# A two-layer hybrid encoder on eight cores: the second layer's modulation, the sample tile and the query chunks change places

## The chip, the cores and the metric

The kernel runs on the 8 cores of one Trainium2 chip, every core with its own part of the batch and no traffic between cores. A core has TensorE (PE), VectorE (DVE), ScalarE (ACT), GpSimd (POOL) and SyncE (SP), each with its own instruction stream; streams wait for each other on semaphores. DMAs are issued from POOL's stream (those that cast f32 to bf16) and from SP's. The metric is device time in microseconds of the slowest core.

## The reference

Each of two layers computes, for prompts of 2048 tokens and for short samples of 16 tokens:

```
mod = silu(c) @ w_ada + b_ada                  # shift, scale, gate, twice: 6 x 1024 values
h = rms_norm(x, norm_mix) * (1 + sc1) + sh1
proj = h @ w_in                                # z, conv channels, dt, q, k, v
y_ssd = ssd_mixer(...)                         # causal conv (width 4), silu, Mamba-2 scan in chunks, gate, norm
q, k = rms_norm(q), rms_norm(k)
o = banded attention with sinks and ALiBi      # 8 q heads, 2 kv heads, window 128
x = x + g1 * (concat(y_ssd, o) @ w_out)
h = rms_norm(x, norm_ffn) * (1 + sc2) + sh2
up = causal depthwise conv (width 3) of h @ w_up        # 2 x 2816 columns
x = x + g2 * ((silu(gate) * u) @ w_down)
```

A core has two prompts and four samples. States and caches go out as well: the scan's state, the last conv inputs, keys and values.

## The kernel before

**Tiles and jobs.** Tokens lie in the free dimension, channels in the partitions. A pass takes 512 tokens of both prompts; there are four passes and two layers, so 16 main jobs `(pass, layer, prompt)` in the order of `mains`. The four samples form one tile of 64 tokens, which joins the last pass as job `(3, layer, 2)`. Weights are streamed anew for each job: input weights `WIN` (8 slices, once a stage), output weights and up-projection weights through the four buffers `WU`, down-projection weights through the four buffers `WD`.

**One order for all engines.** `walk` writes out the order of parts once, and each engine runs through it with its own functions (`pe_up`, `ac_up`, `dv_up`, `po_up` and so on). So an engine executes strictly in `walk`'s order, and a part that it does not own is skipped. In `mixer`, the main job j is mixed while the MLP of the job before, g, is interleaved: 22 up-projections (`up`, each 16 matmuls of 128x512) and 16 down-projections (`dn`, 11 matmuls).

**The order in a mixer.** `begin`, `vd` (v and dt columns, L502), `dt1`; the statistics of g's second norm (`nst`, L489) and its eight chunks (`nap`, DVE L1042 and ACT L818) in two portions around `tri`, `acs`, `sel`, the small decay computations (L543, L1130, L557). Between them and after them the conv channels: `xb` c projects chunk c (L513) and convolves chunk c-1 (L525, then ACT L846, Silu). Seven up-projections follow among them, the others go between and behind the four z chunks (`z`, L534, Silu at L853). Then all six steps of `qk`: chunks 0 to 3 are queries, 4 is the key. Step q projects chunk q (L567), ACT squares it (L879), and the sum over channels of chunk q-1 (L575) goes through Ln (L885) and Exp (L888) on ACT and the product on DVE (L1159). Then four blocks of 128 tokens: `r` (POOL, L1507, two products into the single buffer `RB`), `e` (scan scores, transposes, decay matmuls L599 that read `RB`), `mt`, `s` (attention scores), `m`, `o`, `y4`, `l`, with one down-projection after each of four steps.

**POOL's order.** `up` f issues the weights of f+3 and multiplies the products of f-1 into `ACTT`; `upend` does the last product and issues the eight pieces of output weights (L1445). `r` of block 0 comes after it.

**After the mixer.** `wout` has the eight output projections (`wo`, L750), the squares for both norms on POOL, the first norm of the next job and the conv's diagonal weights `DGX` (`dgx`, L1481). The output projection's chunk d adds into x on DVE (L1280).

**Modulation.** `mod` n takes 256 columns of `w_ada` (`WU` buffers n % 3, 16 matmuls of 6 columns, L479). Numbers 0 to 23 are layer 0, 24 to 47 layer 1. Eight stand ahead of everything, with one slice of `WIN` issued beside each; the other 40 lie between the parts of the first mixer, two or three at a time. Then `wo` of job 0 can start, whose weights are issued after number 47.

**Samples.** Job `(3, l, 2)` comes after the output projection of `(3, l, 1)`, the second norm and the first norm of the samples; its parts run one after another, six down-projections of g between the later ones. Its MLP goes with that of `(3, l, 1)`: each `up` has 16 more matmuls of 64 columns into one bank, `B_UPS` (L772), after its large ones, and DVE copies that bank's last columns to `CFS` (L1321) before it is free.

## Time and profile before

| what | value |
|---|---|
| median of 3 runs (lowest, highest) | 4074.02 us (4056.15, 4511.95) |
| time of the profiled execution | 4047.54 us |
| its span on the slowest core, core 7 | 4045.6 us |
| spans of the eight cores | 4013.3 to 4045.6 us |
| PE, DVE, ACT, POOL busy | 85%, 56%, 47%, 44% of the span |
| instructions | 62570 |
| HBM read, written | 761.38 MB, 20.84 MB |

A busy row gives the time that an engine executes instructions; the remaining time it waits, and a trace row names in brackets how long it idled before the instruction and which engine's instruction, by line, released it. Line numbers are those of the kernel above. TensorE's matmuls of 512 columns take 216 ns each at the clock of 2.4 GHz and 427 ns at 1.2 GHz. An engine's share over the whole span says little here, since the start, the plain jobs, the two sample stages and the tail have different limits.

### The profile page before, as it was taken

To read this page: it belongs to the slowest core of one execution; us is meant where nothing else is said; L and a number is where in the kernel's file an instruction comes from. 1 tells how busy PE (TensorE), PEld (TensorE's weight loads), DVE (VectorE), ACT (ScalarE), POOL (GpSimd) and SP (SyncE) were. 2 spreads that over 40 slices of the span, in tenths; PEclk is the share of its full clock that TensorE was granted. 3 is DMA by queue.
4 is the path that set the end of the run, shared out by engine and by line. 5 is a ranking of instruction groups with operands and counts; after the bars stand their busy time and mean duration, and the time that the engine had idled before them with its cause. 6 is when DMAs were issued, how large, how long until landed. Compare 5 with 4: busy or idle time off the path is not lost.

```text
span 4045.6 us, 62570 instructions; the slowest of 8 cores (4013.3 to 4045.6 us)
## 1 busy us (share of the span) xinstructions
PE 3439.2 (85%) x18172; PEld 1533.3 (38%) x18172; DVE 2264.4 (56%) x4005; ACT 1882.1 (47%) x3901; POOL 1791.5 (44%) x2215
## 2 busy tenths in 40 slices
PE   0648999998999899998999999988999768899677
PEld 0223344443434344443434343433434334343333
DVE  1135656565656566564656565655656438666375
ACT  0215545453636455553636464544546336455342
POOL 3134545444354445453553544454545334345332
PEclk9758999999999999999999999999999879999799
DMA  9894756467656755476656664585656255455365
GB/s 149 94 120 81 123 91 105 79 111 146 105 107 114 121 90 95 79 125 122 114 111 104 109 114 80 92 141 104 114 105 115 41 104 95 68 89 92 50 107 101
DMA packets 206943, 415.39 MB, mean 103 GB/s; under 512 B 33680, under 2 KB 86800, under 8 KB 206608
## 3 DMA queue, kind: packets, MB, share of 16 engines
q0 software_dynamic: 174560, 370.03, 57.3%
q1 hardware_dynamic: 32056, 41.37, 3.4%
q8 instruction: 161, 2.64, 0.3%
q14 instruction: 166, 1.36, 0.1%
HBM read 761.38 MB, written 20.84 MB: 193 GB/s over the span
## 4 chain that ended last, share of the span: by engine, by line
PE 64%; DMA 9%; DVE 9%; ACT 8%; issue 7%; POOL 2%; ACTq 0%; DVEq 0%; SPq 0%; POOLq 0%
PE pp L764 27%; PE pp L791 12%; PE pp L750 5%; DMA WU<-wada 4%; DMA WD<-wdn 4%; PE pp L513 3%; PE pp L534 3%; PE pp L525 2%; PE pp L712 2%; DVE SMP L1328 2%; PE pp L629 1%; PE pp L631 1%; PE pp L567 1%; DVE TMPF L1042 1%; DVE R L1249 1%
## 5 line engine op out<-in xcount | busy, mean ns | idle before, releaser
L764 PE MATMUL pp<-HTB,WU 128*128 128x512 bf16 x5632 | 1241.6, 380 | 3.6 <-DVE HTB L1036 3.6
L764 PEld LDWEIGHTS pp<-HTB,WU 128*128 128x128 bf16 x5632 | 549.2, 98 | 661.6 <-issue 7.7
L791 PE MATMUL pp<-ACTT,WD 128*128 128x512 bf16 x2816 | 680.0, 392 | 43.8 <-DMA WD<-wdn 39.9
L1301 DVE SCALAR_TENSOR_TENSOR R<-pp,VEC,R 128x511 f32<-128x511 f32 x480 | 358.4, 747 | 339.9 <-ACT FH L964 339.9
L960 ACT ACTIVATE R<-pp,VEC 128x512 f32<-128x512 f32 x480 | 373.5, 778 | 272.7 <-PE pp L764 257.3
L1545 POOL TENSOR_TENSOR ACTT<-R 128x512 bf16<-128x512 f32 x240 | 303.1, 1263 | 425.4 <-ACT R L985 341.2
L791 PEld LDWEIGHTS pp<-ACTT,WD 128*128 128x128 bf16 x2816 | 271.4, 100 | 391.8 <-issue 113.6
L1306 DVE SCALAR_TENSOR_TENSOR R<-pp,VEC,R 128x510 f32<-128x510 f32 x480 | 337.0, 744 | 25.3 <-DVE R L1301 0.5
L927 ACT ACTIVATE XBCh<-pp 128x512 f32<-128x512 f32 (+1 forms) x66 | 39.0, 591 | 525.6 <-PE pp L713 525.6
L1528 POOL TENSOR_TENSOR TMPF<-TMPF,SZ 128x512 f32<-128x512 f32 (+1 forms) x66 | 83.3, 1262 | 451.4 <-DVE TMPF L1226 451.4
L1350 DVE SCALAR_TENSOR_TENSOR XT<-pp,MOD,XT 128x512 f32<-128x512 f32 x128 | 96.0, 750 | 321.9 <-PE pp L791 321.7
L1429 POOL DMA_DIRECT2D WU<-wup x352 | 207.9, 591 | 149.7 <-PE pp L764 74.0
L750 PE MATMUL pp<-HTB,WU 128*128 128x512 bf16 (+1 forms) x1152 | 246.6, 376 | 23.3 <-ACT HTB L947 20.3
L513 PE MATMUL pp<-HTB,WIN 128*128 128x512 bf16 (+1 forms) x864 | 223.0, 411 | 23.2 <-DVE DTR L1089 23.2
L960 ACT ACTIVATE ACC<-pp,VEC 128x512 f32<-128x512 f32 x224 | 174.3, 778 | 111.2 <-PE pp L764 101.8
L1301 DVE SCALAR_TENSOR_TENSOR ACC<-pp,VEC,ACC 128x511 f32<-128x511 f32 x224 | 167.0, 746 | 94.5 <-ACT FH L964 94.5
L818 ACT ACTIVATE HTB<-TMPF,MOD 128x512 bf16<-128x512 f32 x256 | 174.5, 721 | 95.3 <-DVE TMPF L1042 93.8
L1507 POOL TENSOR_TENSOR RB<-TRIB,ADTH 128x1024 bf16<-128x1024 bf16 x64 | 123.9, 1935 | 196.6 <-PE pp L599 196.6
L1436 POOL DMA_DIRECT2D WD<-wdn x256 | 145.6, 572 | 115.3 <-PE pp L791 47.2
L1042 DVE SCALAR_TENSOR_TENSOR TMPF<-pp,MOD,XT 128x512 f32<-128x512 f32 x256 | 177.8, 743 | 24.2 <-ACT pp L808 22.0
L1545 POOL TENSOR_TENSOR ACTT<-ACC 128x512 bf16<-128x512 f32 x112 | 141.5, 1263 | 112.4 <-ACT ACC L985 71.8
L1565 POOL TENSOR_TENSOR R<-R,HC 128x4 f32<-128x4 f32 x180 | 35.9, 200 | 345.2 <-DVE R L1301 340.2
(251 smaller groups left out, 5305.4 us busy)
## 6 DMA issues: line engine op xcount, KB each, us to landing
WU<-wup POOLq DMA_DIRECT2D x352, 512.0 KB, 5.9
WD<-wdn POOLq DMA_DIRECT2D x256, 352.0 KB, 6.4
WIN<-win POOLq DMA_DIRECT2D x64, 514.0 KB, 15.4
WU<-wout POOLq DMA_DIRECT2D x128, 256.0 KB, 7.8
WU<-wada POOLq DMA_DIRECT2D x48, 512.0 KB, 10.3
XT<-xT SPq DMA_DIRECT2D x64, 256.0 KB, 5.2
yT<-XT SPq DMA_DIRECT2D x64, 256.0 KB, 3.5
NG<-tv SPq DMA_DIRECT2D x8, 256.0 KB, 3.6
```

Of the source, the lines that this page charges most:

```text
L513: mm = e.matmul(BK[bank][:, :t.NT], lhsT=WIN[:, k, c * 128:(c + 1) * 128], rhs=HTB[:, k, cs], start=k == 0, stop=k == 7)
L750: mm = e.matmul(BK[bank][:, :t.NT], lhsT=w[:, m * 128:(m + 1) * 128], rhs=HTB[:, m, t.c0:t.c0 + t.NT], start=m == 0, stop=m == 7)
L764: mm = e.matmul(BK[bank][:, :], lhsT=WU[f % 4][:, k, u * 128:(u + 1) * 128], rhs=HTB[:, k, t.c0:t.c0 + 512], start=k == 0, stop=k == 7)
L791: mm = e.matmul(BK[bank][:, :t.NT], lhsT=WD[n % NWD][:, fi, :], rhs=src[:, hf * 11 + fi, :], start=hf == 0 and fi == 0, stop=hf == 1 and f ...
L818: e.activation(out=HTB[:, k, t.c0:t.c0 + t.NT], in_=TMPF[k % 3][:, :t.NT], func=AF.Identity, bias=MOD[:, j[1], (kind - 1) * 24 + k, t.seq: ...
L960: e.activation(out=ACC[f % 3][:, u, :], in_=BK[bank], func=AF.Identity, scale=VEC[:, l, col:col + 1], bias=VEC[:, l, 226 + u * 22 + f:227 ...
L1042: e.scalar_tensor_tensor(out=TMPF[k % 3][:, :t.NT], in0=BK[B_N][:, :t.NT], scalar=MOD[:, l, base + 8 + k, t.seq:t.seq + 1], in1=XT[:, k, t ...
L1301: e.scalar_tensor_tensor(out=acc[:, u, 1:512], in0=src[:, u, 0:511], scalar=VEC[:, l, col + 1:col + 2], in1=acc[:, u, 1:512], op0=ALU.mult ...
L1306: e.scalar_tensor_tensor(out=acc[:, u, 2:512], in0=src[:, u, 0:510], scalar=VEC[:, l, col:col + 1], in1=acc[:, u, 2:512], op0=ALU.mult, op ...
L1429: e.dma_start(out=WU[f % 4][:], in_=wup_d[g[1], :, f]).then_inc(*dma("wu%d" % (f % 4), (g, f)))
L1436: e.dma_start(out=WD[n % NWD][:], in_=wdn_d[g[1], :, n % 2, n // 2]).then_inc(*dma("wd%d" % (n % NWD), (g, n)))
L1545: e.tensor_tensor(out=ACTT[:, f, :], in0=ACC[f % 3][:, 0, :], in1=ACC[f % 3][:, 1, :], op=ALU.mult).then_inc(*pool("act", (g, f)))
```

## The change

- **Modulation.** Only layer 0's 24 pieces stay at the start, in four `WU` buffers instead of three; 8 go ahead, 16 into the first mixer, one or two at a time. `w_ada` of layer 0 is laid out so that a piece is one run of 8 KB per partition. Layer 1 becomes 48 half pieces of 128 columns (`mod1`), with two buffers `MODW` in memory that samples use later, and go between the down-projections of the first job's MLP (16) and the second's (32). `WIN`'s first slices are issued after the eighth piece, and the second prompt's x after the first norm's statistics.
- **Samples.** Job `(3, l, 2)` now comes ahead of the mixer of `(3, l, 0)`, inside its `mixer`, with up-projections of g between its parts; its output projection goes beside that of `(3, l, 0)`, and its MLP with that job's. The sample matmuls of an up-projection stand among the large ones, so `B_UPS` must be free at its first matmul. The sample's `MT`, `PT`, `XDT`, `XW` have their own memory.
- **Queries.** The conv chunks no longer start among the norm's chunks. After the norm come the six steps of `qk` with one up-projection after each of the first four, then the halo copy, then the conv chunks, then z. `qk`'s Ln and Exp write to `QT`, which lies in the conv's buffer; so the halo copy into it (`halo`) waits for the key, and the conv's copy on ACT waits for the halo. Of the up-projections 4 go to the queries, 4 to the conv, 4, 4 and 6 behind z chunks 0, 1, 2.
- `load_win` waits for the conv and z chunks instead of the queries. The down-projection ahead of a first block's scores moves behind its `m`.

The core of the diff:

```diff
@@ walk @@
-            todo = iter(range(8, 48))
+            todo = iter(range(8, 24))
+            todo1 = iter(range(48))
...
+            def downs_of(g):
+                share = {0: 16, 1: 32}.get(mains.index(g), 0)
+                for n in range(16):
+                    p["dn"](e, g, n)
+                    for _ in range(share * n // 16, share * (n + 1) // 16):
+                        p["mod1"](e, next(todo1))
+                    yield n
...
+            def samples(j, t, ups):
+                p["begin"](e, j, t)
+                p["vd"](e, j, t)
+                p["dt1"](e, j, t)
+                take(ups, 1)
+                p["tri"](e, j, t)
+                p["acs"](e, j, t)
+                take(ups, 1)
+                p["sel"](e, j, t)
+                for q in range(6):
+                    p["qk"](e, j, t, q)
+                take(ups, 1)
+                p["halo"](e, j, t)
+                take(ups, 1)
+                for c in range(7):
+                    p["xb"](e, j, t, c)
+                    if c % 3 == 2:
+                        take(ups, 1)
+                p["z"](e, j, t, 0)
+                p["r"](e, j, t, 0)
+                take(ups, 1)
+                for part in ("e", "mt", "s", "m", "o", "y4", "l"):
+                    p[part](e, j, t, 0)
+                    if part != "mt":
+                        take(ups, 1)
+                p["end"](e, j, t)
+                take(ups, 1)
...
+                if (3, j[1], 0) == j:
+                    js = (3, j[1], 2)
+                    ts = tile[js]
+                    p["nsq"](e, js, ts, 1, 0)
+                    take(n2, 40)
+                    p["nst"](e, js, ts, 1)
+                    p["nap"](e, js, ts, 1, 0)
+                    for k in range(8):
+                        p["dgx"](e, js, ts, k)
+                    samples(js, ts, ups)
                 p["begin"](e, j, t)
                 p["vd"](e, j, t)
                 p["dt1"](e, j, t)
                 take(n2, 1)
-                p["xb"](e, j, t, 0)
                 p["tri"](e, j, t)
                 take(n2, 4)
                 p["acs"](e, j, t)
-                p["xb"](e, j, t, 1)
                 p["sel"](e, j, t)
                 take(n2, 40)
-                for c in range(2, 6):
+                for q in range(6):
+                    p["qk"](e, j, t, q)
+                    if q < 4:
+                        take(ups, 1)
+                p["halo"](e, j, t)
+                for c in range(6):
                     p["xb"](e, j, t, c)
-                    between(ups, (0, 2, 2, 3)[c - 2])
+                    if c > 1:
+                        take(ups, 1)
                 p["xb"](e, j, t, 6)
                 for b in range(t.nb):
                     p["z"](e, j, t, b)
-                    between(ups, 3)
-                between(ups, 22)
-                for q in range(6):
-                    p["qk"](e, j, t, q)
+                    take(ups, (4, 4, 22, 0)[b] if g is not None else 2)
                 p["r"](e, j, t, 0)
@@ pe_up @@
                 for r_ in room(bank):
                     e.wait_ge(*r_)
+                if len(mlp_tiles(g)) > 1 and u:
+                    for r_ in room(B_UPS):
+                        e.wait_ge(*r_)
                 for k in range(8):
+                    if len(mlp_tiles(g)) > 1:
+                        ms = e.matmul(BK[B_UPS][:, u * 64:(u + 1) * 64], lhsT=WU[f % 4][:, k, u * 128:(u + 1) * 128],
+                                      rhs=HTB[:, k, 1024:1088], start=k == 0, stop=k == 7)
...
-            if len(mlp_tiles(g)) > 1:
-                for r_ in room(B_UPS):
-                    e.wait_ge(*r_)
...
@@ dv_halo @@
+        def dv_halo(e, j, t):
+            e.wait_ge(*on("kt", j))
...
@@ po_mod, po_mod1 @@
-            if n < 8:
-                e.dma_start(out=WIN[:, n, :], in_=win_d[0, :, n, :]).then_inc(*dma("win%d" % n, (0, 0)))
-            if n + 3 < 48:
+            if n + 4 < 24:
                 e.wait_ge(*on("modp", n))
-                load_mod(e, n + 3)
-            if n == 47:
+                load_mod(e, n + 4)
+            if n == 7:
+                for k in range(8):
+                    e.dma_start(out=WIN[:, k, :], in_=win_d[0, :, k, :]).then_inc(*dma("win%d" % k, (0, 0)))
+            if n == 23:
                 for d in range(8):
                     load_wo(e, mains[0], d)
+                for m in range(2):
+                    load_mod1(e, m)
...
+        def po_mod1(e, n):
+            if n + 2 < 48:
+                e.wait_ge(*on("modp1", n))
+                load_mod1(e, n + 2)
```

## Rows read from the trace of the kernel before

**Rows 1.** The page, its first line: span and instructions.

```profile
span 4045.6 us, 62570 instructions; the slowest of 8 cores (4013.3 to 4045.6 us)
```

**Rows 2.** Chain of work that ended last: start us, us, what.

```profile
1429.63 12.10 PE pp L750 x56
1648.46 12.10 PE pp L750 x56
...
3206.33 15.83 PE pp L750 x64
...
3556.03 12.10 PE pp L750 x56
3771.63 16.48 PE pp L750 x64
```

**Rows 3.** Waits of TensorE: total us, times, longest us.

```profile
PE pp L479 <- DMA WU<-wada: 131.2, 30, 12.2
...
PE pp L791 <- DMA WD<-wdn: 39.9, 19, 6.5
```

**Rows 4.** Timeline of TensorE, first 330 us: start, duration, instruction, idle before.

```profile
102.89 3.87 PE L502 MATMUL pp<-WIN,HTB 128*128 128x136 bf16 x32 [9.25 <-ACT HTB L818]
...
206.71 0.34 PE L586 MATMUL pp<-R 64*128 64x128 bf16 x2 [0.89 <-ACT TMPF L885]
...
289.14 0.26 PE L586 MATMUL pp<-R 64*128 64x128 bf16 x1 [0.74 <-DVE HTB L1257]
...
304.75 0.26 PE L586 MATMUL pp<-R 64*128 64x128 bf16 x1 [1.26 <-DVE HTB L1257]
...
322.65 3.45 PE L750 MATMUL pp<-HTB,WU 128*128 128x512 bf16 x8 [1.14 <-ACT HTB L947]
```

**Rows 5.** Windows: stretch, length, busy of PE, PEld, DVE, ACT, POOL, clock, DMA.

```profile
1429.00:1648.00 219.00, 204.46 (x987) 89.18 (x986) 132.32 (x213) 112.69 (x226) 105.14 (x131) 0.98 0.55 90
```

**Rows 6.** DMA view, 222 to 283 us, modulation pieces on their way.

```profile
DMA packets 17774, 9.01 MB, mean 148 GB/s; under 512 B 273, under 2 KB 17767, under 8 KB 17771
```

**Rows 7.** DMA view, 480 to 505 us, WIN and WD on their way.

```profile
DMA packets 1291, 3.96 MB, mean 159 GB/s; under 512 B 144, under 2 KB 144, under 8 KB 1289
```

**Rows 8.** The page, DMA issues: count, KB each, us to landing.

```profile
WU<-wup POOLq DMA_DIRECT2D x352, 512.0 KB, 5.9
```

**Rows 9.** Timeline of all engines, start of a plain mixer, 1640 to 1690.

```profile
1660.44 2.68 PE L502 MATMUL pp<-WIN,HTB 128*128 128x136 bf16 x32
...
1676.18 3.60 PE L513 MATMUL pp<-HTB,WIN 128*128 128x512 bf16 x8
...
1678.98 2.70 ACT L818 ACTIVATE HTB<-TMPF,MOD 128x512 bf16<-128x512 f32 x4 [1.05 <-DVE TMPF L1042]
...
1683.70 6.64 PE L764 MATMUL pp<-HTB,WU 128*128 128x512 bf16 x30
```

**Rows 10.** Timeline of all engines, last up-projections to first decay block.

```profile
1549.78 0.78 ACT L960 ACTIVATE ACC<-pp,VEC 128x512 f32<-128x512 f32 x1 [0.90 <-POOL ACTT L1545]
...
1554.65 3.62 PE L567 MATMUL pp<-HTB,WIN 128*128 128x512 bf16 x16
...
1559.68 4.30 POOL L1445 DMA_DIRECT2D WU<-wout  x8
...
1561.45 0.63 ACT L888 ACTIVATE TMPF<-TMPF 128x512 f32<-128x512 f32 x1
...
1565.79 1.96 POOL L1507 TENSOR_TENSOR RB<-TRIB,ADTL 128x1024 bf16<-128x1024 bf16 x1
...
1570.20 0.59 PE L599 MATMUL pp<-RB,LSTR 128*128 128x512 bf16 x2
```

**Rows 11.** Groups by line, ScalarE's table loads: those at L846.

```profile
L846 ACT ACT_TABLE_LOAD x36 | 46.2, 1283 | 3.0 <-PE pp L525 2.5
```

**Rows 12.** Timeline, up-projections with samples, 3939 to 3952.

```profile
3945.10 0.17 DVE L1321 COPY CFS<-pp 128x16 f32<-128x16 f32 x1
...
3945.41 0.63 PE L772 MATMUL pp<-HTB,WU 128*128 128x64 bf16 x16 [1.68 <-DVE CFS L1321]
```

More of the change, by code:

```diff
@@ L243, in build @@
         mains = [j for j, t in jobs if not t.sample]
+        stage_first = {j[:2]: j for j, t in reversed(jobs)}
         job_before = {jobs[n][0]: jobs[n - 1] for n in range(1, len(jobs))}
@@ L249, in mlp_tiles @@
         def mlp_tiles(g):
[L251 removed]
+            return [tile[g]] + ([tile[3, g[1], 2]] if g[0] == 3 and g[2] == 0 else [])
         def norm_job(g):
@@ L289, in conv_banks @@
         def conv_banks(j):
[L290 removed]
+            return (6,) if j[0] == 3 and j[2] == 1 else (6, 7)
         def walk(p, e):
[L294 to L318 removed]
+            todo = iter(range(8, 24))
@@ new lines, in walk, with take, norm2, ups_of @@
+            todo1 = iter(range(48))
+            def take(parts_, n):
+                for _ in itertools.islice(parts_, n):
+                    pass
+            def norm2(g):
+                for t in mlp_tiles(g):
+                    j = g[:2] + (t.idx,)
+                    if t.sample:
+                        p["nsq"](e, j, t, 2, 0)
+                    yield p["nst"](e, j, t, 2)
+                    for k in range(8):
+                        yield p["nap"](e, j, t, 2, k)
+            def ups_of(g):
+                for f in range(22):
+                    p["up"](e, g, f)
+                    if f == 21:
+                        p["upend"](e, g)
+                    yield f
@@ new lines, in mixer @@
+            def mixer(j, t, g):
+                n2, ups, downs = (norm2(g), ups_of(g), downs_of(g)) if g is not None else (iter(()), mods(40), iter(()))
+                if (3, j[1], 0) == j:
[8 more added lines that the diff above has]
+                    samples(js, ts, ups)
@@ L832, in ac_xb @@
             if c == 0:
-                e.wait_ge(*on("halo" if t.sample else "mbeg", j))
+                e.wait_ge(*on("halo", j))
             if c < 6:
@@ L1080, in dv_begin @@
             e.memset(FEN[:], 0.0).then_inc(*dve("mbeg", j))
+        def dv_halo(e, j, t):
+            e.wait_ge(*on("kt", j))
+            if t.sample:
+                return
+            if t.first:
+                e.memset(XBCh[:, :, 0:3], 0.0).then_inc(*dve("halo", j))
+            else:
+                e.tensor_copy(out=XBCh[:, :, 0:3], in_=CH[j[1]][t.idx][:]).then_inc(*dve("halo", j))
         def dv_vd(e, j, t):
@@ L1499, in po_r @@
                 e.wait_ge(*on("adtl", j))
-                if j == (3, 0, 2):
-                    for k in range(8):
-                        load_win(e, 3, 1, k)
             if x:
@@ L1580, in po_dn @@
             j = mains[mains.index(g) + 1]
-            if n < 8 and j[0] < 3 and j[2] == 1:
+            if n < 8 and j[2] == 1 and j != mains[-1]:
                 load_win(e, *stages[stages.index(j[:2]) + 1], n)
         def prog_pool(e):
-            for n in range(3):
+            for n in range(4):
                 load_mod(e, n)
```

297 lines of the change are left out of this document (126 added, 171 removed).

## The prediction

> **What bounds the kernel now.** I read the page first, then the chain of work that ended last, then TensorE's waits, then the order of instructions in three places. The span of the profiled execution is 4045.6 us [rows 1]. The chain shows the rhythm: each of the 16 main jobs ends in an output projection (L750), and from one to the next a plain job takes 1648.46 - 1429.63 = 218.8 us [rows 2]. Two places are longer. From 3206.33 to 3556.03 is 349.7 us, 131 more than a plain job, and from 3771.63 to the end is 274 us, where I count some 151 for a tail without samples (output projection 14, norm 14, 22 up-projections of 16 matmuls at 216 ns 76, 16 down-projections 38, waits and the last store 9). So the sample tile costs 131 + 123 = 254 us [rows 2]. The start is the third place: TensorE waits 131.2 us for modulation weights [rows 3], and the first output projection comes only at 322.65 [rows 4]. Within a plain job TensorE is the bound with few waits: it is busy 204.46 us of a stretch of 219 [rows 5], and of the 14 idle ones 4.8 lie around the query chunks. So what counts in a plain job is what TensorE finds to do next in its own order.
>
> **The change, part by part.**
>
> *1. Modulation at the start.* Layer 0's 24 pieces stay in front, layer 1's leave it. Before the first v/dt chunk twelve pieces of 512 KB, the eight slices of WIN (514 KB) and the first half of x (8 x 256 KB) must have been asked for, with the second half of x beginning: 12.6 MB and a little. The modulation stretch ran at 148 GB/s [rows 6], long rows at 159 [rows 7]; that gives about 85 us and, with the start, a first chunk at 90 instead of 102.9. WIN now stands behind all of them, so no more is won there. To the first decay block the old kernel needed 206.71 - 102.89 = 103.8 us, waiting for pieces; the remaining 12 pieces need 42 us of DMA after the first four are used, and the matmuls partly run at the half clock, so I take 70 (60 to 85). Then eight output-weight issues (4.30) and two RB products of 1.96 stand on POOL before the first decay block, 10 us in all. The four blocks cost 15.6 each (304.75 - 289.14) and 17.9 from the last to the projection: 64.7 [rows 4]. New first projection: 90 + 70 + 10 + 65 = 235, a gain of 88 (70 to 105).
>
> *2. Layer 1's 48 half pieces* go into the down-projections of the first two jobs, 16 and 32. In the first, WIN (514 KB), WD (352) and a half piece (256) share one slot: 1122 KB at 159 GB/s are 7.1 us against 4.5 us of work a slot for eight slots, 21 us, of which 8 were waited before already (WD's waits are 39.9 us in all [rows 3]): +13. In the second, two pieces a slot with two buffers: the next pair is asked for only when TensorE has used the last. Bytes alone give 864 KB or 5.4 us a slot, +15; a round trip by the up-projection weights (0.6 us to issue each, 5.9 to land [rows 8]) gives some 7.5, +48. The trip is nearest, since POOL stands at each piece; I take +42. With 5 us of matmuls the part costs +60 (30 to 90).
>
> *3. Queries moved, plain jobs.* Three places.
> (a) Up to the first up-projection. Before: 1683.70 - 1660.44 = 23.3 us, with four in-projection chunks and three conv chunks done on the way (9.5 us at 216 ns). The norm's last four chunks wait for the decay chain, which waits for ScalarE's conv chunk and its two table loads; without that chunk the last norm chunk ends 3.5 to 5 us sooner, at 17.9 us in (now 1678.98 + 2.70 [rows 9]). But TensorE has one query chunk to do in that time, so 7.8 us of work is put off: 17.9 + 7.8 - 23.3 = +2.4. The clock adds to it: after the 3.8 us of idling at 1675.76 eight matmuls took 3.60 us against 1.73, the 1.2 GHz level [rows 9]. I take +3.
> (b) Queries among four up-projections. A query chunk needs Square, Ln and Exp on ScalarE (about 0.6 each), an up-projection two centres (0.8 with the copy) and a Silu (like the others) [rows 10]. Silu and Ln/Exp have different tables; a load is 1.28 us; now there are four per mixer, two of them at L846, 36 in the 18 mixers [rows 11]. Each pair needs two: 4.1 + 2.6 = 6.7 us of ScalarE against 5.4 of TensorE (3.45 + 1.73 + 0.22). Followed through, TensorE is 3 to 4 us ahead at the fifth chunk; it must then wait for Square, load, Ln, Exp, the key product, and the halo, which now waits for the key because QT lies in XBCh. The idling is about 8 us, plus 1.5 for the clock, against 3.5 before (part of 14.02 us from 1554.65 to the last query sum): +6. Below, no new idling: -3.5; above, +10.
> (c) The first decay block. In the old kernel POOL works for 13.1 us after the last up-projection ends at 1554.65: last products, eight issues of 4.30 us, then RB until 1567.75. The query chunks covered it, the decay matmul came at 1570.20 [rows 10]. Nothing in POOL's order is changed, but TensorE now has one z chunk (1.73) and 0.9 of transposes there: 13.1 - 2.6 = 10.5 us idle, against 1.2 before. The scores also lose the down-projection ahead of them (0.8). +10 (9 to 12).
> Sum of a plain job: +19 (8 to 25). There are 11 such jobs: +209.
>
> *4. Samples moved.* Their chain of some 105 us now holds 14 up-projections (48 us): output and norm first, 14 us with nothing beside them, then the state load, then single chunks with ScalarE switching tables at most steps. That leaves +57, and 4 for their output projection: +61 in (3,l,0)'s mixer. This mixer has all z chunks behind its up-projections and loses little in (c).
> In the next mixer the up-projections carry samples. Before, their own 16 matmuls stood behind the 16 large ones, and the wait for the copy out of the single bank was 1.68 us, once per 5.7 us [rows 12]. Now each step needs that bank at its first matmul, and the copy comes only after the centre, four taps and a few small ones. What is late next is the whole up-projection: 3.46 + 0.46 + 3.4 = 7.4 us a step. Some of it is filled by other chunks: I get +78 against the old plain mixer, and up to +130 if the clock stays at the lower level. Down-projections +6. Per layer 145, twice 290, less the 254 of now: about +36; with a part of the clock's cost +65 (0 to +140).
>
> *Sum:* 4045.6 - 88 + 60 + 65 + 209 = 4292 us. This profiled run lies 27 us under the median of 4074.0 (4047.5 against it), so for a median I write 4310.
>
> **The rule of the skill.** The load rows (1283 ns) are followed by their activations within 0.1 us, and no drain shows [rows 11]. The Trainium skill, page "ScalarE: Activation LUTs", section "What ACT_TABLE_LOAD costs", puts a switch at about 2.66 us, the load and 1.38 us of drain, and advises to do all of one set before changing. By its figure six switches among the queries would add 8.3 us a mixer, some 125 in all, an estimate from that page.
>
> **The rivals.**
> *A. Not slower.* TensorE finds no new idle place in the plain job: ScalarE keeps ahead and RB is ready. Then a job loses the query idling, 4.8 us: 15 x -5 = -75, and 4045.6 - 88 + 60 + 65 - 75 = 4008, or 4030 as a median. For it: ScalarE is busy 112.69 of 219 us [rows 5], so it has room on the whole. Against it: POOL's 13.1 us are in the rows and have no cover. It decides at about +7 us a job: below, the whole stays within 2% of before.
> *B. Samples hidden.* If the sample steps cost only their matmuls and the old pace of ups, part 4 is -130 in place of +65: 4095, about 4120 as a median, within 2%. Against it stands the single bank.
> *C. Half pieces starve.* If a pair takes a landing of 10 to 15 us as WD does in full queues, part 2 is +150: 4382, about 4400.
> *D. Switches as long as the page's.* As a mechanism: ScalarE would be 8.3 us later at the fifth query chunk in each of 15 mixers, 125 us, 4417, about 4440. Rows [rows 11] speak against it. It is what the page of the Trainium skill named above would mean here.
>
> **How the numbers follow.** My forecast, 4160 to 4380 as its own range, gets 0.63; A 0.12, B 0.12, C 0.09, D 0.04. The predicted time is that of the first, 4310. The range 4100 to 4420 takes in the lower ends of (b) and of part 4, B, and C; it leaves out most of A and D. Two per cent of the median are 81 us, about what a measurement of this kernel can tell from no change: slower is above 4155. From the forecast, C and D I put 0.76 there, B and half of A make 0.15 the same, and 0.09 is left for faster, where part 3 gains and part 4 does not lose.
>
> **What would show it.** In the profile after: the first L750 near 235; in plain jobs a wait of TensorE of 9 to 11 us for RB before the first decay matmul; a wait of 3 to 6 us on the last query sum; some 130 table loads instead of 72; period near 238; up-projections with samples at 7 us or more; waits on the half pieces in the third job. Wrong it would be if RB shows no wait, or if the period stays under 225.

## The result and the profile after

The changed kernel takes 4487.5 us (median of four, 4444.0 to 4695.4), against 4183.3 us of the kernel before beside it (median of four, 4056.2 to 4512.0). Some executions run with one die at a lower clock; they are in these medians, but not in the ratio, 1.0948, 95% interval 1.0824 to 1.1073, nor in any time below, and traces are read on cores with the usual clock. The change makes this kernel 9.5% slower. The profiled execution took 4457.1 us, where the forecast's sum stood at 4292 for the span and 4310 for a median, with a range up to 4420.

The page of the changed kernel, its first line, the busy time of each engine, and the granted clock of TensorE in 40 slices:

```profile
span 4455.4 us, 62814 instructions; the slowest of 8 cores (4416.9 to 4455.4 us)
...
PE 3593.0 (81%) x18172; PEld 1566.5 (35%) x18172; DVE 2249.3 (50%) x4005; ACT 1971.7 (44%) x3975; POOL 1769.7 (40%) x2223
...
PEclk9698998989999999989999999998898798898897
```

The span grew by 410 us. The chain of work that ended last, in order of time, the output projections (L768 now), gives the rhythm as [rows 2] did:

```profile
218.01 3.57 PE pp L768 x8
...
770.75 3.57 PE pp L768 x8
...
1513.76 12.10 PE pp L768 x56
1753.06 12.10 PE pp L768 x56
...
3290.84 13.75 PE pp L768 x112
...
3944.27 13.73 PE pp L768 x112
...
4283.01 12.26 PE pp L768 x56
```

From 1513.76 to 1753.06 a job takes 239.3 us; jobs alternate with WIN loads and without, so the mean is the better figure. The windows view from the third job's projection to the twelfth's, nine periods (columns: stretch, length, busy of PE, PEld, DVE, ACT, POOL, granted clock, DMA share, GB/s), of the kernel before:

```profile
756.90:2761.04 2004.14, 1839.43 (x8857) 800.83 (x8858) 1181.18 (x1886) 1015.63 (x2032) 954.62 (x1167) 0.98 0.63 109
```

and of the changed one:

```profile
770.75:2980.77 2210.02, 1892.39 (x8858) 813.40 (x8859) 1183.91 (x1886) 1060.13 (x2068) 951.83 (x1164) 0.92 0.58 99
```

A period grew from 222.7 to 245.6 us, by 22.9. TensorE's instructions are the same 8858; it idles 17.0 us more a period and is busy 5.9 us more, at a clock of 0.92 instead of 0.98. With that the growth of the span divides, each part beside its forecast:

| part | forecast | measured | from |
|---|---|---|---|
| first output projection | -88 | -105 | 218.01 for 322.65 |
| half pieces, jobs 2 and 3 | +60 | +73 | periods 259.7 and 293.0, less those of before and 2 x 22.9 |
| 11 plain jobs | +209 | +252 | 22.9 each, forecast 19 |
| last four jobs, samples, tail | +65 | +190 | 1474.6 us behind 2980.77 for 1284.5 behind 2761.04 |
| sum | +246 | +410 | |

These are the slowest cores. Cores of one execution differ, in the period of a plain job by up to 1.7 us and in the first projection by up to 22.6 (300.0 to 322.7 in the kernel before). The means of cores 4 to 7 of the changed kernel against the eight of the kernel before are -94 for the first projection, +73 for the half pieces, +23.1 for a plain job and +163 behind the twelfth projection. The last is smaller than in the table because core 1 has a slower tail (see the end).

TensorE's waits, of the changed kernel (total us, times, longest us):

```profile
PE pp L617 <- POOL RB L1554: 155.4, 16, 10.9
PE pp L786 <- DVE CFS L1358: 96.7, 34, 3.7
PE pp L593 <- ACT XBCh L903: 71.2, 18, 5.9
...
PE pp L809 <- DMA WD<-wdn: 38.4, 21, 5.5
...
PE pp L498 <- DMA SMP<-wada: 22.8, 11, 5.8
```

The 131.2 us for modulation weights of [rows 3] are gone; the row of the layer 0 pieces has 18.6 left, and the half pieces have the last row above. The first three rows are the foreseen ones: the first decay matmul behind RB, the query sums behind ScalarE, and the small up-projection matmuls (L786) behind the copy out of the samples' one bank. Two of them are larger and not new: in the kernel before the bank's copy had 51.2 us in 30 waits (L772) and the query sums 28.7 in 35 (L575). Timeline of all engines, last up-projection to the first decay matmul, where [rows 10] stood:

```profile
1901.06 4.30 POOL L1491 DMA_DIRECT2D WU<-wout  x8
...
1905.31 1.97 POOL L1554 TENSOR_TENSOR RB<-TRIB,ADTH 128x1024 bf16<-128x1024 bf16 x1
1907.16 1.96 POOL L1554 TENSOR_TENSOR RB<-TRIB,ADTL 128x1024 bf16<-128x1024 bf16 x1
...
1909.37 1.86 PE L617 MATMUL pp<-RB,LSTR 128*128 128x512 bf16 x4 [10.91 <-POOL RB L1554]
```

And the end of the query chunks, same view:

```profile
1803.92 1.28 ACT L1002 ACT_TABLE_LOAD   x1
...
1805.21 0.63 ACT L1002 ACTIVATE ACC<-ACC 128x512 f32<-128x512 f32 x1
...
1807.08 1.28 ACT L903 ACT_TABLE_LOAD   x1
1808.37 0.60 ACT L903 ACTIVATE XBCh<-pp 128x512 f32<-128x512 f32 x1
...
1809.12 0.59 PE L593 MATMUL pp<-XBCh,BLK 128*128 128x512 bf16 x1 [4.81 <-ACT XBCh L903]
```

### The profile page after: what moved, and what is told of

Its sections match the earlier page's. It is cut to its first block, busy times and chain, and to the rows that moved or that the text cites. A ratio compares the mean times of both kernels' runs of the same rounds, so it can differ in the third digit from the quotient of the medians.

```text
span 4455.4 us, 62814 instructions; the slowest of 8 cores (4416.9 to 4455.4 us)
## 1 busy us (share of the span) xinstructions
PE 3593.0 (81%) x18172; PEld 1566.5 (35%) x18172; DVE 2249.3 (50%) x4005; ACT 1971.7 (44%) x3975; POOL 1769.7 (40%) x2223
## 4 chain that ended last, share of the span: by engine, by line
PE 62%; DVE 9%; issue 9%; DMA 8%; ACT 8%; POOL 4%; DVEq 0%; ACTq 0%; POOLq 0%; SPq 0%
PE pp L788 27%; PE pp L809 11%; PE pp L531 4%; PE pp L768 4%; DMA WD<-wdn 3%; PE pp L585 2%; PE pp L543 2%; PE pp L647 2%; PE pp L649 2%; POOL RB L1554 2%; DVE TMPF L1070 1%; PE pp L552 1%; PE pp L730 1%; DMA SMP<-wada 1%; DVE R L1343 1%
## 5 line engine op out<-in xcount | busy, mean ns | idle before, releaser
L788 PE MATMUL pp<-HTB,WU 128*128 128x512 bf16 x5632 | 1360.9, 397 | 29.4 <-ACT HTB L836 24.4
L788 PEld LDWEIGHTS pp<-HTB,WU 128*128 128x128 bf16 x5632 | 569.6, 102 | 760.2 <-issue 187.3
L809 PE MATMUL pp<-ACTT,WD 128*128 128x512 bf16 x2816 | 705.0, 404 | 42.5 <-DMA WD<-wdn 38.4
L768 PE MATMUL pp<-HTB,WU 128*128 128x512 bf16 (+1 forms) x1152 | 240.0, 369 | 18.3 <-ACT HTB L964 18.3
L1575 POOL TENSOR_TENSOR TMPF<-TMPF,SZ 128x512 f32<-128x512 f32 (+1 forms) x66 | 83.5, 1265 | 419.8 <-DVE TMPF L1263 419.8
L786 PE MATMUL pp<-HTB,WU 128*128 128x64 bf16 x704 | 148.3, 211 | 107.9 <-DVE CFS L1358 96.7
L1237 DVE TENSOR_TENSOR R<-R,GSB 128x512 bf16<-128x512 bf16 x128 | 135.9, 1101 | 151.0 <-ACT R L917 150.7
L617 PE MATMUL pp<-RB,LSTR 128*128 128x512 bf16 (+1 forms) x264 | 83.9, 450 | 155.4 <-POOL RB L1554 155.4
## 6 DMA issues: line engine op xcount, KB each, us to landing
WIN<-win POOLq DMA_DIRECT2D x64, 514.0 KB, 16.9
```

What stands on the lines that cost most here:

```text
L768: mm = e.matmul(BK[bank][:, :t.NT], lhsT=w[:, m * 128:(m + 1) * 128], rhs=HTB[:, m, t.c0:t.c0 + t.NT], start=m == 0, stop=m == 7)
L786: ms = e.matmul(BK[B_UPS][:, u * 64:(u + 1) * 64], lhsT=WU[f % 4][:, k, u * 128:(u + 1) * 128], rhs=HTB[:, k, 1024:1088], start=k == 0, st ...
L788: mm = e.matmul(BK[bank][:, :], lhsT=WU[f % 4][:, k, u * 128:(u + 1) * 128], rhs=HTB[:, k, t.c0:t.c0 + 512], start=k == 0, stop=k == 7)
L809: mm = e.matmul(BK[bank][:, :t.NT], lhsT=WD[n % NWD][:, fi, :], rhs=src[:, hf * 11 + fi, :], start=hf == 0 and fi == 0, stop=hf == 1 and f ...
```

## Where a plain job lost its 22.9 us

I cut the timeline of TensorE in nine plain jobs at the output projection, the first up-projection, the end of the last one, the first decay matmul and the next output projection, and took means. Kernels of the experiments below stand beside the two (us, one core of each; over the eight cores of the changed kernel the blocks take 81.0 to 83.4 and the period 244.1 to 245.8):

| stretch | before | changed | RB early | queries back | no switches | queries at the norm |
|---|---|---|---|---|---|---|
| to the first up-projection | 40.7 | 34.9 | 35.1 | 40.0 | 34.6 | 55.2 |
| up-projections | 89.1 | 114.1 | 114.7 | 89.1 | 108.7 | 90.0 |
| to the first decay matmul | 15.4 | 13.2 | 2.1 | 15.4 | 13.2 | 2.1 |
| four blocks, to the projection | 77.6 | 83.3 | 84.9 | 79.6 | 83.5 | 86.1 |
| period | 222.7 | 245.6 | 236.8 | 224.0 | 240.0 | 233.4 |

Work was moved between the stretches, so it has to be taken off. The first stretch gave up four in-projection and three conv chunks and took a query chunk, 7.8 us at 216 ns; it is 5.8 shorter: +2.0, forecast (a) +3. The second took those 9.5 us and 7.9 of queries and gave up a z chunk, 1.7: 15.7, and it is 25.0 longer: +9.3. The third gave up 9.7 us of queries and took 1.7: -8.0, and it is 2.2 shorter: +5.8. The last two are 15.1 together, forecast (b) and (c) +16. What the forecast had not is the fourth row, +5.7 in the blocks (+5.1 in the means of eight cores).

## The experiments

**1. RB earlier.**

```diff
                 p["xb"](e, j, t, 6)
+                p["r"](e, j, t, 0)
                 for b in range(t.nb):
                     p["z"](e, j, t, b)
                     take(ups, (4, 4, 22, 0)[b] if g is not None else 2)
-                p["r"](e, j, t, 0)
```

> Only the first block's decay rows (RB, built on GpSimd) are moved in every mixer's order: ahead of the z chunks instead of behind them, so they stand ahead of the 18 later up-projections' products. Theory (the plain job's loss is (c), TensorE idle 10 us before the first decay matmul because RB comes behind the products and the output-weight issues): the wait L617 <- RB (155.4 us, 16 times) goes to under 20 us, the period of a plain job falls from 246 to about 236, and the whole from 4457 to about 4310. Rival (the decay matmul then waits for something else that ends just as late, such as the state, the last up-projections' products, or the loss is the lower granted clock in itself): the RB row goes but the period stays at 243 or more, and the whole above 4420.

Measured 4336 to 4359 us, ratio to the kernel before 1.0736 (1.0707 to 1.0766). Its windows view over the nine periods, and its waits of the decay and score matmuls:

```profile
764.58:2896.03 2131.45, 1871.95 (x8685) 813.05 (x8858) 1171.12 (x1886) 1059.37 (x2068) 949.10 (x1164) 0.94 0.59 103
```

```profile
PE pp L647 <- ACT R L917: 32.6, 16, 2.6
...
PE pp L617 <- ACT SZ L871: 18.2, 13, 1.8
```

The RB row is gone and the period is 236.8, as the theory had it; the whole is 26 to 49 us longer than the 4310 that it gave. The third stretch wins 11.1 us, the blocks give 1.6 back (the scores' wait was 20.2 us in all, now 32.6), and the period falls by 8.8 (from 245.1 to 237.1 in the means of eight cores). So this loss comes from one part's place in GpSimd's order.

**2. Queries back** behind the up-projections. With them the conv chunks go back among the norm's chunks, and Ln and Exp of the main tiles write to `TMPF` again, so that the halo copy no longer waits for the key. Everything else is as changed.

```diff
                 take(n2, 1)
+                p["halo"](e, j, t)
+                p["xb"](e, j, t, 0)
                 p["tri"](e, j, t)
...
-                for q in range(6):
-                    p["qk"](e, j, t, q)
-                    if q < 4:
-                        take(ups, 1)
...
                 for b in range(t.nb):
                     p["z"](e, j, t, b)
-                    take(ups, (4, 4, 22, 0)[b] if g is not None else 2)
+                    take(ups, 3)
+                take(ups, 22 if g is not None else 3)
+                for q in range(6):
+                    p["qk"](e, j, t, q)
```

> The main tiles' query chunks stand at their old place again (behind all up-projections and z chunks), and the conv chunks among the norm's, with the old buffers for the square roots; start, half pieces and samples stay as changed. Theory (part 3 of the prediction, +22.9 us measured for each of 15 mixers with up-projections): a plain period of 219 to 224 instead of 246, and the whole near 4457 - 13 x 23 = 4160, or down to 4110 if the mixers of the sample stages gain as much. Rival (part of the longer period comes from the later product and output-weight order or from the moved sample handling, not from the queries' place): the plain period stays above 232 and the whole above 4250.

Measured 4155.0 and 4161.6 us. Windows view, nine periods:

```profile
746.02:2762.24 2016.22, 1854.05 (x8858) 802.09 (x8859) 1183.55 (x1886) 1016.37 (x2032) 951.93 (x1164) 0.97 0.63 109
```

The period is 224.0, so 21.6 of the 22.9 us hang on the order of queries and conv chunks and on the buffer that ties the halo to the key; the run does not part these. The other 1.3 are the sum of 2.0 in the blocks (79.6 for 77.6) and 0.7 gained in the first stretch; this run left the down-projections of the blocks in the new order, but no run tells whether that is the reason. The move costs this kernel some 290 us.

**3. The samples' small matmuls behind the large ones**, with the wait for their bank there too.

```diff
-                if len(mlp_tiles(g)) > 1 and u:
-                    for r_ in room(B_UPS):
-                        e.wait_ge(*r_)
                 for k in range(8):
-                    if len(mlp_tiles(g)) > 1:
-                        ms = e.matmul(BK[B_UPS][:, u * 64:(u + 1) * 64], ...
                     mm = e.matmul(BK[bank][:, :], ...
+            if len(mlp_tiles(g)) > 1:
+                for r_ in room(B_UPS):
+                    e.wait_ge(*r_)
+                for u in range(2):
+                    for k in range(8):
+                        mm = e.matmul(BK[B_UPS][:, u * 64:(u + 1) * 64], ...
```

> Only the samples' 16 small up-projection matmuls are moved: behind the 16 large ones of the same step, as in the kernel before, where the wait for the single bank also stands. Theory (the single bank at the first matmul makes a step of these 44 wait for the step before it; its row is 96.7 us, 34 times, besides low clock): some 90 to 150 us less in the two jobs (3,0,1) and (3,1,1), the whole 4310 to 4370. Rival (ScalarE and VectorE need as long for a step with samples wherever the small matmuls stand; the wait only changes its place): the two jobs stay within 20 us of 356 and 343, and the whole within 1% of 4457.

Measured 4330.3 and 4332.7 us, ratio 1.0701 (1.0675 to 1.0727). The periods of the jobs (3,0,1) and (3,1,1) fall from 356.2 and 342.6 to 295.3 and 288.5, 115 us of the 127; the rest is mostly the tail, 157.1 us here and 172.4 on the changed kernel's core 1, which is a matter of its clock and not of this edit (see the end). Timeline of the changed kernel, a step of 9.40 us from bank to bank, and the next of 7.72:

```profile
3460.26 0.19 PE L786 MATMUL pp<-HTB,WU 128*128 128x64 bf16 x1 [3.65 <-DVE CFS L1358]
...
3462.11 0.61 PE L788 MATMUL pp<-HTB,WU 128*128 128x512 bf16 x1
...
3469.34 0.17 DVE L1358 COPY CFS<-pp 128x16 f32<-128x16 f32 x1
...
3469.66 0.19 PE L786 MATMUL pp<-HTB,WU 128*128 128x64 bf16 x1 [3.65 <-DVE CFS L1358]
...
3477.38 0.19 PE L786 MATMUL pp<-HTB,WU 128*128 128x64 bf16 x1 [3.65 <-DVE CFS L1358]
```

and of this run, where a step takes 5.70:

```profile
3443.02 0.63 PE L790 MATMUL pp<-HTB,WU 128*128 128x64 bf16 x16 [1.62 <-DVE CFS L1358]
...
3443.48 3.62 PE L782 MATMUL pp<-HTB,WU 128*128 128x512 bf16 x16
...
3448.72 0.63 PE L790 MATMUL pp<-HTB,WU 128*128 128x64 bf16 x16 [1.62 <-DVE CFS L1358]
```

The same copy releases them. Behind the large matmuls its wait is 1.62 us, since sixteen of them run while VectorE gets to it; ahead of them nothing runs, and the wait is 3.65. In the step of 9.40 us seven pairs start 0.48 us apart (the large matmul at 0.61 us is one of theirs), the half clock, and the rest 0.24. The step from 3469.66 has the same wait and keeps the full clock: it takes 7.72. Of the nine steps from 3423 to 3514 us with no other chunk in them, six take 9.40 and three 7.72.

**4. No modulation of layer 1.** `share = 0`, no loads, layer 1's modulation filled with a constant.

> Layer 1's modulation is left out: its 48 half pieces are neither loaded nor multiplied, and layer 1 is modulated by a constant. Theory (the half pieces cost the second and third job 72.6 us, by the periods of 259.7 and 293.0 against some 243 for the others): both periods fall to 240 to 248, and the whole to 4370 to 4400. Rival (the first jobs are long because of the other transfers, WIN and the down-projection weights beside them): the periods stay above 250 and 270, the whole above 4420.

Measured 4365.6 to 4386.6 us, ratio 1.0807 (1.0772 to 1.0841). The two periods fall to 243.0 and 236.0: 73.7 us less, the 73 of the table. The first loses 17 of it with one piece in each slot, the second 57 with two.

**5. No table switches among the queries.** The first three up-projections of a job leave out their Silu, so what this run computes is not the kernel's result.

```diff
-            e.activation(..., in_=ACC[f % 3][:, 1, :], func=AF.Silu)...
+            e.activation(..., func=AF.Identity if f < 3 else AF.Silu)...
```

> The changed kernel with one function replaced: the first three up-projections' gates of every job pass through Identity instead of Silu (part of the computation is changed), so that ScalarE needs no table switch among the query chunks; every instruction otherwise stays, and the order too. Of the +22.9 us of a plain job, 8.7 went with the early RB; 14 are left for (a) and (b). Theory (the switches, four more per mixer at 1.28 us, make TensorE idle at the key's sum and the halo): some 100 table loads fewer, a plain period of 238 to 242 instead of 245.6, the whole 4350 to 4400. Rival (the 14 us are the order's: norm chunks with nothing beside them and a lower clock, ScalarE's loads hidden): the period falls by under 2 us and the whole stays above 4420.

Measured 4387.5 us. Its windows view and its wait of the query sums:

```profile
772.14:2932.06 2159.92, 1874.42 (x8858) 809.43 (x8858) 1183.36 (x1886) 991.22 (x2014) 951.71 (x1164) 0.93 0.58 101
```

```profile
PE pp L593 <- ACT XBCh L903: 31.1, 18, 5.9
```

ScalarE has 54 instructions fewer in nine periods, six switches a mixer, and is busy 7.7 us less in each. The period falls by 5.6 us, so a switch costs 0.93 us of its 1.28: most of it is on the path. Period and whole are as the theory had them. All of that lies in the second stretch (114.1 to 108.7).

**6. Queries among the norm's chunks**, RB early.

```diff
                 take(n2, 1)
+                p["qk"](e, j, t, 0)
                 p["tri"](e, j, t)
                 take(n2, 4)
                 p["acs"](e, j, t)
+                p["qk"](e, j, t, 1)
                 p["sel"](e, j, t)
+                p["qk"](e, j, t, 2)
                 take(n2, 40)
-                for q in range(6):
+                for q in range(3, 6):
                     p["qk"](e, j, t, q)
-                    if q < 4:
-                        take(ups, 1)
```

> Two edits on the changed kernel: the early RB, and the query chunks put among the norm's chunks (three between norm, decay sums and norm, three behind, with no up-projection between them). Theory (a query chunk beside the norm is as good a cover as the old kernel's convolution chunks, its functions share the norm's table, and no Silu comes between): no idle place of (a), (b) or (c) is left, a plain period of 219 to 226 against 245.6 and 236.8 with the early RB alone, the whole 4120 to 4200. Rival (six query chunks in a row are bound by ScalarE, 1.8 us each plus the norm's own chunks, and VectorE's order holds them behind the norm): a period of 230 to 238, the whole near 4300.

Measured 4271.1 to 4277.0 us, ratio 1.0527 (1.0494 to 1.0559). The period is 233.4, the rival's. The up-projections are as short as before (90.0), but the first stretch is 55.2: six chunks wait for ScalarE one after the other, and for banks that the decay sums and v/dt hold. Waits of the query matmuls in this run:

```profile
PE pp L586 <- DVE WDEC L1175: 44.0, 16, 2.9
...
PE pp L586 <- DVE DTR L1126: 20.5, 13, 4.0
```

So the new place gains 3.4 us over run 1, and 9.4 against the old place (run 2) stay lost. My theory that queries cover the norm as well as the convolution does fell.

**7. All together, queries among the norm's chunks.** Runs 3 and 6 with the half pieces as 16 each in the first mixer's blocks and the first two jobs' down-projections.

> The early RB and the queries among the norm's chunks, with the samples' small up-projection matmuls behind the large ones, and layer 1's half pieces spread: 16 each into the first mixer's blocks and the first two jobs' down-projections, instead of 0, 16 and 32. If the parts' gains add (-23 in each of 13 to 15 jobs, -120, -40 to -60): 4457 - 310 - 120 - 50 = 3980, under the kernel before. Rival (the half pieces move the wait into the first mixer, since DMA still brings layer 0's pieces and the output weights there): the first projection comes 30 to 50 us later and the spread gains nothing, the whole near 4030.

Measured 4144.1 and 4152.4 us, ratio 1.0217 (1.0172 to 1.0262): 164 us over the sum that I expected. By that sum early RB and queries were to give 310 us and the spread 50; run 6 gives some 185 for the first two, and the third projection comes 14 us sooner than in run 6 (746.3 in the mean of cores 0 to 3, for 760.7).

**8. All together, queries behind the up-projections.** Runs 2 and 3 with the same spread:

```diff
-                share = {0: 16, 1: 32}.get(mains.index(g), 0)
+                share = {0: 16, 1: 16}.get(mains.index(g), 0)
...
-                ... if g is not None else (iter(()), mods(40), iter(()))
+                ... if g is not None else (iter(()), mods(40), mod1s(16))
```

> The queries at their old place, the samples' small matmuls behind the large ones, the half pieces spread as in the run beside it. From the periods of the single edits: second job done at 690 instead of 746, nine plain jobs at 224, and 1391 - 115 = 1276 us behind them: 3980. If the two interact (the clock rises with fewer waits) 3940; if the spread gains nothing 4035. Against the run beside it this says whether the queries are best behind the up-projections or among the norm's chunks.

Measured 4008.3 and 4016.7 us, ratio 0.9883 (0.9839 to 0.9926). It lies between the 3980 of the expectation and its 4035 for a spread that gains nothing. It is 1.2% under the kernel before, which is less than the 2% that count here, and some 440 us under the changed one. On its core 6 the third projection comes at 721.4 instead of 746.0 in run 2. Windows view of that core:

```profile
721.43:2745.07 2023.64, 1835.34 (x8686) 802.35 (x8858) 1182.90 (x1886) 1015.55 (x2032) 953.13 (x1166) 0.97 0.62 108
```

The new start and the samples' new place are thus worth having once the other two edits are out: the third projection comes at 721.4 for 756.9, and behind the twelfth this kernel needs 1259 us where the kernel before needs 1284.5. In the means over the cores the two gains are 22 and 24 us, and the plain jobs, 2 to 3 us longer each than before, take most of one of them back.

**9 and 10. Two other ways to share out the half pieces**, 24 and 24 in the jobs, or 8 in the first mixer and 20 and 20, else as in 8.

> Queries at their old place, the samples' small matmuls behind the large ones, and the 48 half pieces as 24 and 24 in the first two jobs' down-projections (the changed kernel has 16 and 32), none in the first mixer. Theory (a half piece costs only where two or more stand in a slot, so the second job's 57 us are most of the 73): 8 pieces fewer there save 15, 8 more in the job with WIN cost 8 to 12; the end of the second job at 738 to 746, the whole 4030 to 4040. Rival (each job's DMA is what counts, and the job with WIN is the fuller one): 750 or more there, the whole 4050.

> The same with 8 half pieces in the first mixer's blocks and 20 and 20 behind. With 16, 16 and 16 the first projection came 20 us later (247 against 227) and the end of the second job 25 us sooner (721 against 746). Theory (in the first mixer a piece costs 1.2 us, in the slots behind it up to 2.4 once there are more than one a slot): near 725, the whole 4010 to 4020, no better than with 16. Rival (the first mixer's blocks hide the first 8 pieces and pay only for the rest): 710, the whole under 4000.

With 24 and 24: 4029.2 to 4049.7 us, ratio 0.9964 (0.9941 to 0.9987). Cores of one execution differ by 8 to 16 us in the third projection, so I take means over the cores: it comes at 739.2 with 16 and 32 (run 2), at 740.7 with 24 and 24, at 734.2 with 8 in the first mixer (cores 0 to 5), and at 721.0 with 16 there (cores 2 to 7). So moving 8 pieces from the second job to the first gains nothing; the first 8 that go into the mixer gain 0.8 us each, the next 8 1.6. Of the run with 8, 20 and 20 the first die's cores end at 4012.6 us in the median, within its theory's 4010 to 4020, but neither theory had 734 for the third projection (near 725, or 710).

**11. The wait for RB filled** with matmuls without a use.

```diff
+            if b == 0 and not t.sample and j in mains[1:]:
+                for r_ in room(B_D[0]):
+                    e.wait_ge(*r_)
+                for _ in range(44):
+                    e.matmul(BK[B_D[0]][:, :], lhsT=IDB[:], rhs=BIAS[:, 0, 0:4, :], start=True, stop=True)
             e.wait_ge(*on("r", (j, b)))
```

> The changed kernel, with 44 matmuls without a use (128 x 512, 9.5 us at full clock) ahead of the first decay matmul of each mixer, where TensorE waits 10.9 us for RB; their result is overwritten. By the rows of nine plain jobs, of the +22.9 us 15.2 are idle time of TensorE and 7.7 are longer busy time. Theory (those 7.7 are the clock, which falls after idle stretches such as this one; the four blocks take 83.3 instead of 77.6 us for it): with TensorE busy through the wait the blocks take 78 to 80, the plain period 240 to 243, the whole 4370 to 4410, though work is added and none removed. Rival (the blocks are longer for what GpSimd and ScalarE still have to do): the period stays within 1.5 us of 245.6 or grows.

Windows view of core 4:

```profile
765.56:2959.34 2193.78, 1948.66 (x9073) 849.88 (x9253) 1180.53 (x1886) 1060.20 (x2068) 952.03 (x1164) 0.94 0.58 100
```

The period is 243.8 there and 242.9 on core 7, the shortest. The fair measure is the same four cores in both kernels (4 to 7): the period falls from 245.0 to 243.7 us in the mean, the blocks from 82.0 to 80.6, the other stretches stay, and the spans, 4402.5 to 4432.8 us for 4416.9 to 4429.3, show no gain. In the blocks the granted clock is 0.98 before, 0.92 in the changed kernel and 0.95 here. So 9.5 us of added matmuls cost nothing, and filling this one wait is worth some 1.2 us a job, less than the 1.7 by which cores of one execution differ. That is the direction of the theory and under half of its size: the fall lies within the 1.5 us of the rival, and 4370 to 4410 for the whole was missed. (The split of 15.2 and 7.7 us in the expectation came from grouped rows of the timeline, which overlap; the windows views give 17.0 and 5.9.)

**12. The samples' steps without up-projections among them.**

```diff
-                    samples(js, ts, ups)
+                    samples(js, ts, iter(()))
```

> The changed kernel without the 14 up-projections among the samples' steps in the mixers of (3,0,0) and (3,1,0); they follow in the main tile's part, so nothing is left out. Theory (the chain of the samples is bound by what waits for what, and the up-projections fill it; this is why the samples cost (3,l,0) some 57 us and not 105): the periods of these two mixers grow from 302 to 330 to 345, and the whole by 55 to 80. Rival (the up-projections make the chain itself longer, through ScalarE's table switches and VectorE's taps): they grow by less than 15.

Measured 4433.3 us. The periods are 301.3 and 299.5, as before the edit (302.4 and 301.1). Timeline, first v/dt matmuls of the samples and of the main tile behind them, changed kernel:

```profile
3015.22 1.19 PE L520 MATMUL pp<-WIN,HTB 128*64 128x136 bf16 x8 [3.92 <-DVE HTB L1064]
...
3117.64 2.06 PE L520 MATMUL pp<-WIN,HTB 128*128 128x136 bf16 x32
```

and this run:

```profile
3014.66 1.19 PE L520 MATMUL pp<-WIN,HTB 128*64 128x136 bf16 x8 [3.92 <-DVE HTB L1064]
...
3064.32 3.90 PE L520 MATMUL pp<-WIN,HTB 128*128 128x136 bf16 x32
```

The chain is 49.7 us long by itself and 102.4 with fourteen up-projections in it. The windows view of these two stretches has TensorE busy 26.75 us at a clock of 0.53, and 78.80 at 0.84, so it idles 22.9 and 23.6: the up-projections add 52 us of busy time and fill none of the chain's waits. My theory fell, and the rival's figure came. The likeliest reason, which no run tells apart, is that an up-projection brings centres, taps and a table switch to the two engines for which the chain waits.

## Why the prediction was off

The direction, slower, was right, and so was the mechanism of parts 1 and 2, of the two waits of part 3 and of the single bank in part 4; the size was 164 us short, and the time lies outside the range. By its own steps:

*Part 4, samples, is the step that failed: +65 forecast (0 to +140), +190 measured.* Behind the twelfth projection the four jobs take 411 us more than four old plain ones (79.7, 133.5, 78.4 and 119.9), where the forecast had 290 and 29 for the clock: 92 short. The old kernel's samples cost 243 us by the same count (1284.5 less 4 x 222.7 and a tail of 151), not 254: 11 more. The last 21 are no matter of the samples: the tail takes 172.4 us instead of the 151 taken for it, on a core whose clock is at 0.81 there.

In the 92, 56 are the up-projections with samples. I had the right wait, 3.4 us for 3.65, and built the step at the full clock, 7.4 us, with the half clock only as an upper end; steps that keep the full clock do take 7.72, but most take 9.40, seven pairs 0.24 us late each. Run 3 shows that the bank's place costs 115 us in these two jobs.

The other 36 are in the samples' own mixers. I took a chain of some 105 us, output and norm included, to hold 48 us of up-projections as cover, which leaves 57. That overlap is the wrong step: run 12 has the same periods with none of them in the chain. Counted from where a plain job has its first v/dt matmul, 16.9 us behind the projection in the mean, the samples' part alone takes 69 and 67 us there, and 120 and 117 with 52 us of up-projections in it. That is 20 of the 36; no run splits the rest.

*Part 3, plain jobs: +19 forecast, +22.9 measured.* (a), (b) and (c) came to 2.0 and 15.1 where I had 3 and 16; the RB wait was 10.9 against 10.5 and the wait on the last query sum up to 5.9 against 3 to 6. The step put at nothing without a reason was the four blocks, +5.7: in means over cores 1.4 of it go when the RB wait is filled (run 11) and 1.5 are there with the queries back as well (run 2); what makes the rest is open. Less the 1.9 that (a) to (c) came out under, it makes the part's 43 us over 11 jobs.

*Part 2, half pieces: +60 forecast (30 to 90), +73 measured,* 17 and 57 for the two jobs, where I had 13 and 42 and five of matmuls. Run 4 gives 74. *Part 1, start: -88 forecast, -105 measured,* with the first v/dt matmul at 66.56 us, where I had 90; in the means over cores it is -94, since the old kernel's slowest core has the latest first projection of its eight.

The rivals: A (no new idling in a plain job) falls, by 17.0 us of idling. B (samples hidden) falls by part 4. C (half pieces starve) falls, at 73 and not 150. D (longer table switches) falls by run 5. [rows 11] have only the length of a load, 1283 ns; the rows above show that the next activation starts at once (1803.92 and 1805.21), and six switches cost a mixer 5.6 us (the page has 150 loads in all, where I expected 130). By the 2.66 us that the Trainium skill, page "ScalarE: Activation LUTs", section "What ACT_TABLE_LOAD costs", gives for a switch, ScalarE would have lost 16 us a mixer; run 5 gave it back 7.7, the loads alone, and the measurement decides. The page's advice in its section "Rules for kernel authors", to do all of one set before switching, holds here all the same.

All three parts that cost time came out above the value taken, and in two of them the clock behind a wait added to it. The range reached the upper ends one at a time and not together.

## What to carry to other kernels

Ask of a chunk that is to be moved what it hides where it stands: the query chunks covered what the up-projections leave on GpSimd ahead of the first decay block, and in the new place they met a table set that is not theirs. In this kernel the wait for a single bank was far cheaper behind the step's large work than ahead of it. And work put among the steps of a chain of waits need not fill them; time the chain without it first. Read more than the slowest core before a difference of one or two us a job is given a cause.

## What the hardware showed

A wait of 3.65 us was followed by seven pairs at the half clock in one step and by the full clock in the next, a wait of 1.62 by the full clock. Filling a wait of 10.9 us with 9.5 us of matmuls without a use shortened the job by 1.2 us in the mean of four cores.

In the tail of the changed kernel's slowest core, core 1, TensorE does not idle and yet has a clock of 0.81, which is neither of its two usual levels (windows view):

```profile
4350.00:4400.00 50.00, 50.00 (x192) 20.68 (x191) 33.45 (x48) 26.24 (x60) 22.57 (x33) 0.81 0.64 106
```

Its timeline there:

```profile
4359.62 12.78 PE L788 MATMUL pp<-HTB,WU 128*128 128x512 bf16 x48
```

That is 266 ns for a matmul of 512 columns instead of 216. The same stretch of the tail on the four cores of that die (windows view, 0 to 3):

```profile
4320.00:4400.00 80.00, 77.28 (x288) 31.94 (x292) 48.89 (x70) 36.89 (x84) 35.18 (x51) 0.80 0.62 102
4320.00:4400.00 80.00, 79.49 (x303) 32.97 (x304) 54.82 (x79) 42.12 (x96) 37.81 (x55) 0.81 0.68 112
4320.00:4400.00 80.00, 79.26 (x362) 35.34 (x360) 60.99 (x87) 50.52 (x110) 41.60 (x61) 0.99 0.73 124
4320.00:4400.00 80.00, 77.15 (x349) 34.17 (x348) 54.70 (x78) 42.30 (x93) 40.57 (x59) 0.98 0.75 128
```

The tail takes 170.2 and 172.4 us on cores 0 and 1, and 150.8 to 154.8 on the other six. The Trainium skill, page "TensorE: Matmul & The Clock Gate", section "Seeing it yourself", describes such a level, 13/16 of the full clock, which takes a whole die once three of its cores run dense matmuls. The level agrees: 216 ns by 16/13 are 266. The extent does not: here two cores of a die have it while the other two run dense matmuls at 0.98 and 0.99, and the measurement decides. The forecast had no such term; it is some 20 of the 190 us of part 4.
